# The last addition of the rotary embedding: from GpSimd to VectorE in a two-layer hybrid decoder

**Trace summary.** The page is one execution under the profiler, slowest core; times in us unless marked ns, Lnnn a source line. Parts: engine busy times, 40 slices in busy tenths (PEclk is TensorE's granted clock), DMA queues, the critical chain, the costliest instruction groups (busy, mean ns, idle before and its releaser), DMA issues.

```text
span 2524.8 us, 32180 instructions
## 1 busy us (share of the span) xinstructions
PE 2377.5 (94%) x11866; PEld 1952.4 (77%) x11866; DVE 1376.5 (55%) x2015; ACT 1005.0 (40%) x1864; POOL 1130.3 (45%) x857
## 2 busy tenths in 40 slices
PE   7899998999889989999988999999898999899998
PEld 6677897877677868888866778988677777788886
DVE  6767665545553557777766675621555534412323
ACT  3354554254454332322333555533444432322331
POOL 1355544443433544444533654455443344444542
PEclk9999999999999989999999999999998999899998
DMA  6211123621112435455422121232111132233231
GB/s 232 81 62 50 55 87 128 200 76 59 59 59 67 164 103 201 170 196 192 154 92 67 51 74 52 76 101 92 59 59 59 59 117 92 76 99 100 93 100 50
DMA packets 84812, 250.27 MB, mean 99 GB/s; under 512 B 7472, under 2 KB 34480, under 8 KB 79280
## 3 DMA queue, kind: packets, MB, share of 16 engines
q1 hardware_dynamic: 84656, 248.22, 29.3%
HBM read 244.00 MB, written 4.19 MB: 98 GB/s over the span
## 4 chain that ended last, share of the span: by engine, by line
PE 33%; issue 30%; POOL 12%; POOLq 11%; DVE 7%; ACT 3%; DVEq 2%; DMA 1%; ACTq 1%; SPq 0%
POOL w_lo L1749 11%; POOLq L1751 11%; PE gemm L553 6%; PE gemm L555 5%; PE gemm L554 5%; PE aux L714 3%; PE gemm L576 3%; PE gemm L577 3%; PE gemm L578 3%; ACT swap L1061 1%; PE aux L618 1%; PE aux L701 1%; PE aux L725 1%; DVE probs L1610 1%; PE aux L730 1%
## 5 line engine op out<-in xcount | busy, mean ns | idle before, releaser
L1749 POOL TENSOR_TENSOR w_lo<-raw,w_hi 128x512 fp32r<-128x512 f32 x704 | 963.4, 1389 | 1159.0 <-ACT w_hi L903 1147.4
L903 ACT ACTIVATE w_hi<-raw 128x1024 fp32r<-128x1024 f32 x352 | 371.2, 1057 | 690.0 <-PE gemm L555 620.5
L553 PE MATMUL gemm<-h_hi,w_hi 128*128 128x512 f32 x1504 | 608.5, 405 | 25.1 <-DVE conv L1414 19.7
L555 PE MATMUL gemm<-h_hi,w_lo 128*128 128x512 f32 x1504 | 593.3, 395 | 0.0
L554 PE MATMUL gemm<-h_lo,w_hi 128*128 128x512 f32 x1504 | 593.0, 394 | 0.0
L553 PEld LDWEIGHTS gemm<-h_hi,w_hi 128*128 128x128 f32 x1504 | 288.1, 192 | 86.3 <-issue 29.8
L555 PEld LDWEIGHTS gemm<-h_hi,w_lo 128*128 128x128 f32 x1504 | 286.7, 191 | 62.6
L554 PEld LDWEIGHTS gemm<-h_lo,w_hi 128*128 128x128 f32 x1504 | 287.8, 191 | 58.9 <-issue 1.9
L553 PE MATMUL gemm<-op_hi,w_hi 128*128 128x512 f32 x608 | 238.6, 392 | 0.2
L555 PE MATMUL gemm<-op_hi,w_lo 128*128 128x512 f32 x608 | 236.8, 389 | 0.0
L554 PE MATMUL gemm<-op_lo,w_hi 128*128 128x512 f32 x608 | 236.6, 389 | 0.0
(11 more groups left out here) (195 smaller groups left out, 3481.1 us busy)
## 6 DMA issues: line engine op xcount, KB each, us to landing
raw<-stream SPq DMA_DIRECT2D x336, 512.0 KB
ada_late<-stream SPq DMA_DIRECT2D x30, 1024.0 KB, 4.8
ada_early<-stream SPq DMA_DIRECT2D x40, 256.0 KB, 3.8
raw<-stream SPq DMA_DIRECT2D x32, 256.0 KB
ada_pe<-stream SPq DMA_DIRECT2D x4, 1024.0 KB, 16.1
ada_first<-stream SPq DMA_DIRECT2D x4, 1024.0 KB, 18.1
x<-xT SPq DMA_DIRECT2D x2, 2048.0 KB, 10.8
xsave<-x SPq DMA_DIRECT2D x1, 2048.0 KB, 7.4
```

The source lines that it names most:

```text
L553: mm(o, w_hi[:, slot, k, cols], hi[:, k, :], start=k == 0, stop=False)
L555: last = mm(o, w_lo[:, slot, k, cols], hi[:, k, :], start=False, stop=k == KB - 1)
L903: A(w_hi[:, slot, ks], raw[:, slot, ks], ACT.Copy).then_inc(hi_ready, 1)
L1749: gp.tensor_tensor(w_lo[:, slot, ks], raw[:, slot, ks], w_hi[:, slot, ks].bitcast(F32), ALU.subtract)
```

**Old kernel.**

- time, median of 3 runs (lowest to highest): 2526.64 us (2525.63 to 2526.95)
- the profiled execution: its time, its span: 2526.64 us, 2524.8 us
- TensorE busy (matmul): 2377.5 us, 94%
- VectorE busy: 1376.5 us, 55%
- GpSimd busy: 1130.3 us, 45%
- ScalarE busy: 1005.0 us, 40%
- mean granted clock of TensorE: 0.973
- attention, layer 0 and layer 1: about 530 to 810 us and 1755 to 2030 us

**Computes.**

```python
def apply_rope(t, cos, sin):
    half = t.shape[-1] // 2
    cos = cos[None, :, None, None, :]
    sin = sin[None, :, None, None, :]
    tf = t.astype(jnp.float32)
    t1, t2 = tf[..., :half], tf[..., half:]
    return jnp.concatenate([t1 * cos - t2 * sin, t2 * cos + t1 * sin], axis=-1).astype(t.dtype)
...
    q = apply_rope(q.reshape(bsz, s, h, 2, d), cos, sin)
    k = apply_rope(k.reshape(bsz, s, h, 2, d), cos, sin)
...
        sc = jnp.einsum("bhiqd,bhikd->bhiqk", q_blk, kt).astype(jnp.float32) * scale
        pr = jax.nn.softmax(jnp.where(mask, sc, -jnp.inf), axis=-1)
        attn = pr[:, :, 0] - lam * pr[:, :, 1]
        return jnp.einsum("bhqk,bhkv->bhqv", attn.astype(vt.dtype), vt)
```

**Change tried.** The addition moves from GpSimd to VectorE. `rope` on VectorE no longer waits for the addition of the block before, drains once more between the product with the sines and the addition, and signals `rope` itself. `rope_sum` on GpSimd, its two places in the program and the semaphore `turned` are gone.

```diff
                 def rope(n, k, j):
                     dve.wait_ge(S_["swap"], mid_at(l, "swap", 2 * k + j) + 1)
-                    dve.wait_ge(S_["rope"], mid_at(l, "rope", 2 * k + j - 1) + 1 + ROPE_CREDIT)
                     TT(qc[:], gb[2 * (n % 2) + j][:], rope_cos[:], ALU.mult).then_inc(bank_free[n % 2], 1)
                     TT(swap[:, j], swap[:, j], rope_sin[:], ALU.mult)
-                    dve.drain().then_inc(S_["turned"], 1)
+                    settle()
+                    TT((qT, kT)[k % 2][:, k // 2 % 2, j, :], qc[:], swap[:, j], ALU.add)
+                    dve.drain().then_inc(S_["rope"], 1)
...
-                def rope_sum(k, j):
-
-                    pool.wait_ge(S_["turned"], mid_at(l, "turned", 2 * k + j) + 1)
-                    gp.tensor_tensor((qT, kT)[k % 2][:, k // 2 % 2, j, :], qc[:], swap[:, j], ALU.add)
-                    pool.drain().then_inc(S_["rope"], 1)
-
                 for tick in range(T_FIRST, T_ATT):
...
-                    for n in since(tick, U_Q, U_Q + 2, 1):
-                        rope_sum(n - U_Q, 0)
-                        rope_sum(n - U_Q, 1)
...
-                    for j in range(2):
-                        for m in since(T_ATT + n, U_AT, U_AO, 1 + j):
-                            kind, k = AT_UNITS[m - U_AT]
-                            if kind in ("q", "k"):
-                                rope_sum(2 * k + (kind == "k"), j)
```

More of the change, by code:

```diff
@@ L172 @@
                 "z_act": 16, "z_used": 16, "y_sq": 4, "y_ms": 4, "y_rs": 4, "yn": 16, "y_hi": 16, "y_lo": 16,
-                "swap": 16, "turned": 16, "rope": 16, "v": 4, "mx": 32, "e": 32, "p": 32, "pt": 32, "o_sq": 8, "o_ms": 8, "o_rs": 8,
+                "swap": 16, "rope": 16, "v": 4, "mx": 32, "e": 32, "p": 32, "pt": 32, "o_sq": 8, "o_ms": 8, "o_rs": 8,
                 "on": 8, "o_hi": 8, "o_lo": 8, "gt": 8, "gt_used": 8,
```

**Predicted.** TensorE was taken to bound the kernel. Terms of -2 us (stall, half counted), -1 us (cosine product) and -1 us (earlier w_lo) sum to -4, rounded to -3: 2523 us, range 2511 to 2535.

**Outcome.** The kernel now needs 0.82% more time.

| | before | changed |
|---|---|---|
| time, median (lowest to highest) | 2526.25 us (2525.63 to 2526.95) | 2546.41 us (2545.76 to 2549.16) |
| ratio, 95% interval | | 1.0082 (1.0064 to 1.0099) |
| span of the profiled execution | 2524.8 us | 2543.0 us |
| VectorE busy, GpSimd busy | 1376.5 us, 1130.3 us | 1399.3 us, 1088.3 us |
| mean granted clock of TensorE | 0.973 | 0.970 |

The kernel is 20 us slower. GpSimd lost 42 us of work and VectorE gained 23 us.

The account below looks back on a forecast made before the run.

Parts of the forecast that it names:

- TensorE as the bound, and a loop nearly as long: In attention, TensorE bounds; the exp, swap, rope, difference, maxima loop is nearly its step; scores waited 0.19 us for exp.
- the stall goes away: In attention's 24 blocks, VectorE's 0.9 us stop at the tiny product ends, outweighing 0.75 us added: -3.6 us, half counted, -2.
- The other side: Strongest contrary case: w_lo starts before the tiny product, stalling VectorE; 0.5 us lost per step, 2538 us; slower by over 0.2%: 0.24.
- The small terms: Two gains of 1 us each: cosine product not waiting for GpSimd ahead of attention, and GpSimd starting w_lo sooner.
- second block's cosine product: Ahead of attention, it no longer waits for GpSimd: -1 us of TensorE's 6.3 us of waiting.
- The earlier w_lo: GpSimd starts w_lo up to 1 us sooner, reloading weights sooner and freeing it for a head's norm: -1 us, an estimate.

**Why the prediction was wrong.**

**The main cause of the measured +20 us.** The addition was put into the one loop that paces attention in its rope steps (exp, swap, rope, difference, maxima, exp, over ScalarE and VectorE), at 0.76 us each (0.69 us and a drain), 24 x 0.76 = 18.2 us; and taking it from GpSimd gave back only 2.8 us, because the subtraction that makes w_lo moved into its place and stopped the same stretch of VectorE. That is 15.4 us. The steps that hold a rope grew by 14.4 us in sum, and the attention of both layers by 16.4 us; a step of 10.03 us and the one behind it of 9.68 us grew to 10.79 and 10.45 us. Three runs show it. With the same additions on VectorE, but behind the maxima where VectorE idles, the kernel took 2506.9 us against 2546.4 us. With the addition on neither engine it took 2514.7 us. With the addition left in the rope, and only w_lo held back until the difference was done, it took 2516.5 us, less than the kernel before (2524.1 us beside it).

**What the addition cost in all.** From no addition to the addition inside the rope, the ratios to the kernel before go from 0.9957 to 1.0082, 1.25% or 31.6 us. The addition's own time is 18.2 us of it. Another 68.5 - 53.6 = 14.9 us is longer stops of VectorE beside GpSimd: 0.76 us later, the tiny product and the scaling mostly no longer begin ahead of w_lo. These sum to 33 us, near the 31.6 us between the medians. How much of it was hidden is open: in the two profiled executions, where the 14.9 us were read, the spans differ by 23.5 us, and that without the addition was 6.6 us slower than its median.

**TensorE as the bound, and a loop nearly as long: half right.** I said that TensorE bounds the kernel and that the loop was nearly as long as its step, by a row in which the scores waited 0.19 us, and counted half of any change in it. The loop was longer. Before the change TensorE was idle for 6.8 us of four rope steps of 39.2 us in sum, at a granted clock of 1.00, and a rope step 72 us behind the one of 0.19 us shows 1.94 us of waiting for exp. Most steps with a rope took 9.7 to 10.3 us. The first step without one behind them took 8.64 us in five of six places, and even that was not TensorE's own length: with w_lo held back it fell to 7.33 us. What is added to such a loop counts in full where the loop paces the step, as in the step from 9.68 to 10.45 us. It does not in all: rope steps come in groups of four, and the fourth of the second and of the third group, in both layers, grew by 0.2 us on the mean. Why those four grew less was not tried.

**The step that failed: "the stall goes away".** The tiny product behind a rope (one column, line 1607) took 1.07 us beside GpSimd's addition instead of 0.16, and I took off 0.9 us for each block, so that 0.75 us of added work came out as a gain of 0.15 us. In sum VectorE's stops did go from the tiny product (25.2 to 14.7 us), but into the scaling behind it (9.0 to 28.0 us); the stretch from the reciprocal through both to the end of the difference went from 71.3 to 68.5 us, -2.8 us where I had 24 x 0.9 = 21.6 us. GpSimd's addition had not only stopped VectorE, it had also held w_lo back by about 1 us, past the tiny product. What stopped VectorE was whichever GpSimd instruction was running when VectorE's began: with w_lo held back until the difference was done, in the otherwise unchanged new kernel, the stretch fell to 31.9 us and the time to 2516.5 us. The Trainium skill, SBUF — State Buffer, section "Who interferes with whom", says that a VectorE instruction with two SBUF inputs contends with a GpSimd instruction that reads SBUF, since its second input comes through a shared read interface. The Trainium skill, SBUF — State Buffer, section "SBUF: two separate sides", says that the one of the two that starts first keeps the shared ports for its whole instruction. The trace agrees: GpSimd's addition began at 556.17 us and the tiny product at 556.43, and they ended at 557.47 and 557.50. What I had left out is that another GpSimd instruction was queued behind the one that left.

**The other side, as I gave it: right in kind, short in size.** I named exactly this, w_lo starting just before the tiny product and holding it and the difference, but priced it at 0.5 us a step, 2538 us, and gave it the lesser chance; my range ended at 2535 us, below that time. Had the stops come back in full, the whole 0.76 us would have been lost in each step: 2526 + 18 = 2544 us, 2 us from the measured time. They came back but for 2.8 us.

**The small terms.** For the second block's cosine product ahead of attention, which no longer waits for GpSimd, I took 1 us out of 6.3 us in which TensorE waited for the cosine product. That was a misreading: all six of these waits lie inside attention, the first at 565 us, and none ahead of it, so there was nothing to gain there. They fell to 1.4 us with the change, but the kernels with no addition and with it deferred show 7.1 and 8.1 us, so this cannot be put down to the move of the work. The earlier w_lo was to reload weights sooner and to free GpSimd for the norm of a head, -1 us: VectorE's wait for that norm was 47.7 us in 16 times before and 47.8 us after, and TensorE's waits for w_lo were 0.5 and 1.4 us, so the term was zero.

**What is not a cause, and what stays open.** The first rope started at 511.5 us before and 513.8 us after, with nothing changed ahead of it; in the three other kernels it started at 512.5, 514.8 and 517.0 us. That is variation between executions. It also means that the 18.2 us between the two spans equal 24 x 0.76 by chance. The 15.4 us are 5 us less than the 20 us between the medians, and just below the interval of that difference (16 to 25 us). TensorE's clock may have a part in the rest. Its mean over the whole program hardly moved (0.973 and 0.970), but in attention it went from 0.96 (layer 0) and 0.94 (layer 1) to 0.94 and 0.93, while the waits for exp grew from 24.1 to 38.2 us, and the same matmuls kept TensorE busy for 7.2 us more. It is not what lengthened the rope steps: the step from 10.03 to 10.79 us had a granted clock of 1.00 in both kernels, and that from 9.68 to 10.45 us, which grew by as much, 1.00 and 0.75. Whether it cost time in steps without a rope was not tried apart. Nor was it tried how much of the 7.9 us between no addition and the deferred addition is more than the 4.8 us of drains.

**What to carry to other kernels.**

Find the loop that paces a stage by looking where the busiest engine stands idle in it (TensorE for 6.8 of 39.2 us, though busy for 94% of the span), and by following one step from kernel to kernel (9.68 us before, 10.45 us with 0.76 us more in the rope, 8.58 us with the addition deferred); a busy share of 55% says nothing about an engine whose instructions stand in that loop. Work moved onto such an engine belongs where it waits: the same addition cost 20 us against the kernel before when it stood behind the rope, and with it behind the maxima the kernel was 0.75% faster than before. And before a stop by a neighbour's instruction is taken off, look what that neighbour does next: the next instruction in its queue may start sooner and stop the same work.

**What the runs showed of the hardware.**

A one-column product on VectorE (128x1) takes 0.16 us and took up to 1.07 us beside GpSimd's addition in the kernel before, and ended with it (557.50 and 557.47 us, 629.71 and 629.70 us); with the addition deferred it once took 1.18 us beside w_lo. A scaling of SBUF data with only one tensor input was stopped as well (1.59 us instead of 0.48 at 512 columns), which I had not reckoned with; the cosine product, which reads one input from PSUM, took 0.69 us all 32 times. The changed kernel's groups of the cosine product, and of the addition with two SBUF inputs:

```profile
L1520 DVE TENSOR_TENSOR qc<-gemm,rope_cos x32: 690/692/692, 513.8 to 1979.1; 128x512 f32<-128x512 f32 x32
L1523 DVE TENSOR_TENSOR qT<-qc,swap x16: 691/693/1625, 515.2 to 1959.9; 128x512 f32<-128x512 f32 x16
```

The three numbers are the shortest, median and longest in ns: the addition is also stopped itself, up to 1.63 us, ahead of attention. GpSimd takes the same addition in 1.29 us. The Trainium skill, SBUF — State Buffer, section "Who interferes with whom", says that `tensor_scalar`, which this scaling is, can enter modes that use both ports and can then contend with GpSimd. The trace agrees: the scaling was stopped, and undisturbed it grew by 0.07 us for each 128 columns (0.28 us at 128, 0.48 at 512), where the difference, with two SBUF inputs, grew by 0.13 (0.35 at 128, 0.75 at 512).
